# Up projection with the norm on its input from the fourth channel block on, taps read from PSUM, all low parts on VectorE

**Profile.** The page is one execution under the profiler, slowest core; times in us unless marked ns, Lnnn a source line. Parts: engine busy times, 40 slices in busy tenths (PEclk is TensorE's granted clock), DMA queues, the critical chain, the costliest instruction groups (busy, mean ns, idle before and its releaser), DMA issues.

```text
span 635.1 us, 10829 instructions; the slowest of 8 cores (624.4 to 635.1 us)
## 1 busy us (share of the span) xinstructions
PE 567.1 (89%) x3900; PEld 525.3 (83%) x3900; DVE 465.9 (73%) x733; ACT 368.1 (58%) x677; POOL 257.1 (40%) x353
## 2 busy tenths in 40 slices
PE   3788889999999999999988889768899899989996
PEld 2687688898988989898988878668898888988885
DVE  2367775777767766677778888897999999995444
ACT  4485667566675566755465667544656556554333
POOL 2102354426234362443325844562556566552000
PEclk9998899999999999999998889978999999999999
DMA  6871132102311023110034112817654454554511
GB/s 163 246 235 37 44 119 84 51 2 71 129 34 35 2 99 100 35 70 1 2 103 150 33 51 84 265 35 224 244 177 152 141 172 153 172 187 146 197 61 67
DMA packets 30324, 69.44 MB, mean 109 GB/s; under 512 B 2752, under 2 KB 13248, under 8 KB 30272
## 3 DMA queue, kind: packets, MB, share of 16 engines
q1 hardware_dynamic: 30272, 68.76, 34.0%
HBM read 67.70 MB, written 1.05 MB: 108 GB/s over the span
## 4 chain that ended last, share of the span: by engine, by line
PE 34%; DVE 32%; issue 12%; ACT 11%; DMA 8%; POOL 1%; SPq 1%; DVEq 0%; ACTq 0%; POOLq 0%
DVE stick L979 6%; DVE conv L1221 5%; PE pj_ps L1654 5%; PE z_ps L1654 5%; PE pj_ps L1388 5%; PE pj_ps L1390 4%; PE pj_ps L1389 4%; DVE up_lo L1062 3%; PE o_ps L1556 3%; DVE wT L992 3%; ACT z_ps L655 2%; DMA xn<-in_x_rows 2%; ACT conv L846 2%; DMA w_st<-in_w_k 2%; PE wT_ps L1534 2%
## 5 line engine op out<-in xcount | busy, mean ns | idle before, releaser
L1276 POOL TENSOR_TENSOR weight<-beta,stick 128x512 f32<-128x512 f32 (+2 forms) x71 | 72.6, 1023 | 175.2 <-DVE stick L979 89.7
L979 DVE TENSOR_TENSOR_SCAN stick<-z_ps,carry,beta 128x256 f32<-128x256 f32 (+1 forms) x128 | 86.8, 719 | 21.4 <-ACT z_ps L655 21.0
L1221 DVE SCALAR_TENSOR_TENSOR conv<-x_own,cols,conv 128x256 f32<-128x256 f32 x88 | 84.4, 961 | 9.0 <-ACT conv L846 7.4
L1388 PE MATMUL pj_ps<-x_hi,wk_hi 128*128 128x256 f32 x224 | 65.1, 290 | 0.0
L1388 PE MATMUL pj_ps<-wv_hi,x_hi 128*128 128x512 f32 x128 | 53.0, 414 | 12.4 <-DVE wv_lo L877 12.4
L1390 PE MATMUL pj_ps<-x_hi,wk_lo 128*128 128x256 f32 x224 | 63.3, 283 | 0.0
L1389 PE MATMUL pj_ps<-x_lo,wk_hi 128*128 128x256 f32 x224 | 63.3, 283 | 0.0
L1259 POOL TENSOR_TENSOR x_lo<-x_f,x_hi 128x512 fp32r<-128x512 f32 (+2 forms) x32 | 38.7, 1212 | 56.4 <-ACT x_hi L591 56.4
L1556 PE MATMUL o_ps<-wT,v_both 128*128 128x256 f32 (+1 forms) x256 | 39.9, 299 | 15.4 <-DVE wT L992 15.4
L654 ACT ACTIVATE beta<-z_ps 128x512 f32<-128x512 f32 (+1 forms) x64 | 37.4, 584 | 24.1 <-PE z_ps L1515 23.2
L1389 PE MATMUL pj_ps<-wv_lo,x_hi 128*128 128x512 f32 x128 | 51.3, 400 | 0.0
(11 more groups left out here) (270 smaller groups left out, 1883.2 us busy)
## 6 DMA issues: line engine op xcount, KB each, us to landing
up_f<-in_w_up SPq DMA_DIRECT2D x30, 512.0 KB, 4.3
xn<-in_x_rows SPq DMA_DIRECT2D x14, 512.0 KB, 3.8
mix<-in_w_up SPq DMA_DIRECT2D x14, 512.0 KB, 4.5
up_f<-in_w_down SPq DMA_DIRECT2D x14, 512.0 KB, 3.7
x_f<-in_xT SPq DMA_DIRECT2D x24, 256.0 KB, 2.6
wo_f<-in_w_out SPq DMA_DIRECT2D x16, 256.0 KB, 3.4
mix<-in_w_down SPq DMA_DIRECT2D x6, 512.0 KB, 3.5
w_st<-in_w_v SPq DMA_DIRECT2D x8, 256.0 KB, 8.1
```

The costliest lines, as they stand in the source:

```text
L979: last = dve.tensor_tensor_scan(stick[u % 2][rows, e, SUB - w:SUB][:, ::-1], rest[:, ::-1], beta[u % 2][rows, e, 0:w], start, ALU.mult, AL ...
L1221: dve.scalar_tensor_tensor(out=conv[j % 2][h][:, :], in0=us(j, h)[:, HALO - back:HALO - back + SUB], scalar=column(w + h * n_ff + j), in1= ...
L1276: pool.tensor_tensor(unit_view(weight[u % 2], u, 0, w), unit_view(beta[u % 2], u, 0, w), unit_view(stick[u % 2], u, SUB - w + 1, w), ALU.m ...
L1388: pe.matmul(bank, w_hi, m_hi, start=first, stop=False)
```

**Old kernel.**

- median of the runs shown: 634.18 us
- profiled execution, span of core 7 (the slowest): 635.1 us
- spans of the eight cores: 624.4 to 635.1 us
- time of the profiled execution beside its span: not listed apart
- TensorE busy (matmul): 567.1 us, 89%
- VectorE busy: 465.9 us, 73%
- ScalarE busy: 368.1 us, 58%
- GpSimd busy: 257.1 us, 40%
- granted TensorE clock, mean: 0.972 on core 7

**Reference program.**

```python
x = x + rmsnorm(mix, norm_mix_post[l])
h = rmsnorm(x, norm_ffn_pre[l])                       # x / rms(x) * gain
up = causal_depthwise_conv(h @ w_up[l], conv_w[l], conv_b[l])   # 3 taps along the tokens
gate, val = up[..., :D_FF], up[..., D_FF:]
f = (jax.nn.silu(gate) * val) @ w_down[l]
x = x + rmsnorm(f, norm_ffn_post[l])
```

**Patch.** From tile j = 3 on (`RAW = 3`) the up projection takes its input with the row factor in it: VectorE makes x2T * gain * r2_b in eight parts (hn_part, two buffers), ScalarE copies the high part (hn_hi), VectorE takes the low part (hn_lo). The results of these tiles need no scaling: ScalarE's first tap and VectorE's two taps read the PSUM banks, and a bank is free after the second tap of VectorE. The tiles 0 to 2 are done as before, with a buffer of their own each for the scaled result.

Around it: the sum of squares stands behind block 3 on TensorE; the low parts of blocks 4 to 6, which stood ahead of the reciprocal on VectorE, stand behind it, two of them among the hn parts; ScalarE's high parts of blocks 4 and 5 stand among its hn copies; the blocks 6 and 7 are multiplied side by side, part by part as hn comes. All low parts of weights from block 4 on are VectorE's; GpSimd keeps those of the blocks 0 to 3, and the products.

```diff
+RAW = 3
+            hn_hi, hn_lo = r_.sb("hn_hi", [P, kc, own], F32R), r_.sb("hn_lo", [P, kc, own], F32R)
...
         def us(j, h):
-            return x_own[:, (j % 2) * 2 + h, :]
+            return x_own[:, 2 * j + h, :]
+        def hn_part(b):
+            return x_own[:, 2 * RAW + b % 2, :]
...
+        def bank_read(j, h):
+            return (u_scaled, 2 * j + h + 1) if j < RAW else (conv_step, 4 * j + 2 * h + 2)
...
             @block.scalar
...
-                high_up(4)
-                high_up(5)
+                for b in range(kc):
+                    act.wait_ge(hn_scaled, b + 1)
+                    act.activation(hn_hi[:, b, :], hn_part(b), ACT.Copy).then_inc(hn_hi_done, 1)
+                    if b in (1, 4):
+                        high_up(4 + b // 4)
                 load_table(ACT.Silu, 2)
                 high_up(6)
                 high_up(7)
...
-                        act.wait_ge(u_scaled, 2 * j + h + 1)
+                        if j < RAW:
+                            act.wait_ge(u_scaled, 2 * j + h + 1)
+                        else:
+                            act.wait_ge(up_done, 2 * j + h + 1)
...
+                        u = us(j, h) if j < RAW else up_bank(j)[:, h * BANK:h * BANK + own]
...
             @block.vector
...
-                low_up(4)
-                low_up(5)
-                low_up(6)
                 invert(r2_b, x2_root, 1, r2_done)
...
+                for b in range(kc):
+                    if b >= 2:
+                        dve.wait_ge(hn_done, b - 1)
+                    dve.scalar_tensor_tensor(out=hn_part(b), in0=x2T[:, b, :], scalar=column(col_ffn + b), in1=r2_b[:, :],
+                                             op0=ALU.mult, op1=ALU.mult).then_inc(hn_scaled, 1)
+                    if b == 0:
+                        scale_u(0)
+                    else:
+                        low_hn(b - 1)
+                    if b in (3, 5):
+                        low_up(4 + b // 5)
+                low_hn(kc - 1)
+                low_up(6)
+                low_up(7)
                 for j in range(n_ff):
+                    if 0 < j < RAW:
+                        scale_u(j)
...
-                            if j >= 1 and h == 0:
-                                low_up(2 * j + 6)
+                            if j >= 1:
+                                low_up(2 * j + h + 6)
...
             @block.gpsimd
...
-                low_up(7)
-                    if j == 1:
-                        low_up(9)
-                    if 2 <= j < n_ff - 3:
-                        low_up(2 * j + 7)
...
             @block.tensor
...
-                pe.wait_ge(x2_sum, n_fold)
-                pe.matmul(z_ps[1][:, 0:own], ones[:, :], mix[:, 0, :], start=True, stop=True).then_inc(ss2_done, 1)
...
-                            pe.wait_ge(u_scaled, 2 * (j - 3) + h + 1)
+                            pe.wait_ge(*bank_read(j - 3, h))
+                        if q == 2 * RAW:
+                            pe.wait_ge(*up_rest(q + 1))
+                            pe.wait_ge(*bank_read(j - 3, 1))
+                            for k in range(kc):
+                                pe.wait_ge(hn_done, k + 1)
+                                for side in range(2):
+                                    m = up_block(q + side, k)
+                                    if k == kc - 1:
+                                        m.then_inc(up_done, 1)
+                            continue
...
+                        if q == FIRST_UP:
+                            pe.wait_ge(x2_sum, n_fold)
+                            pe.matmul(z_ps[1][:, 0:own], ones[:, :], mix[:, 0, :], start=True, stop=True).then_inc(ss2_done, 1)
...
-                pe.wait_ge(u_scaled, 2 * max(j + 1 for j in range(n_ff) if j % 3 == 2))
+                pe.wait_ge(*bank_read(max(j for j in range(n_ff) if j % 3 == 2), 1))
```

More of the change, by code:

```diff
@@ L291, in build @@
             n.sem(x) for x in ("y_done", "x2_done", "x2_sq", "x2_sum", "ss2_done", "x2_root", "r2_done", "u_scaled", "h2_hi_done", "h2_done"))
-        up_in, up_hi_done, first_up_lo, next_up_lo, up_lo_even, up_lo_odd, up_done = n.sems("up_in", 6), n.sem("up_hi_done"), n.sem("first_up_lo"), n.sem("next_up_lo"), n.sem("up_lo_even"), n.sem("up_lo_odd"), n.sem("up_done")
+        up_in, up_hi_done, first_up_lo, later_up_lo, up_done = n.sems("up_in", 6), n.sem("up_hi_done"), n.sem("first_up_lo"), n.sem("later_up_lo"), n.sem("up_done")
+        hn_scaled, hn_hi_done, hn_done = n.sem("hn_scaled"), n.sem("hn_hi_done"), n.sem("hn_done")
         tap_done, conv_step, silu_done, f_done, f_hi_done, f_lo_done = (
@@ L392, in up_rest @@
                 return first_up_lo, q + 1
-            if q < 7:
-                return next_up_lo, q - 3
-            return (up_lo_even, up_lo_odd)[q % 2], (q - 7 - (q + 1) % 2) // 2 + 1
+            return later_up_lo, q - 3
+        def bank_read(j, h):
+            return (u_scaled, 2 * j + h + 1) if j < RAW else (conv_step, 4 * j + 2 * h + 2)
         def up_bank(j):
@@ L842, in _ @@
                     for h in range(2):
-                        act.wait_ge(u_scaled, 2 * j + h + 1)
+                        if j < RAW:
+                            act.wait_ge(u_scaled, 2 * j + h + 1)
+                        else:
+                            act.wait_ge(up_done, 2 * j + h + 1)
                         if j >= 2:
                             act.wait_ge(f_done, j - 1)
-                        act.activation(conv[j % 2][h][:, :], us(j, h)[:, HALO:], ACT.Identity,
+                        u = us(j, h) if j < RAW else up_bank(j)[:, h * BANK:h * BANK + own]
+                        act.activation(conv[j % 2][h][:, :], u[:, HALO:own], ACT.Identity,
                                        scale=column(col_w[2] + h * n_ff + j), bias=column(col_b + h * n_ff + j)).then_inc(tap_done, 1)
@@ L1200, in _, with scale_u, low_hn @@
                     dve.tensor_tensor(mix[:, 0:n, :], mix[:, 0:n, :], mix[:, n:2 * n, :], ALU.add).then_inc(x2_sum, 1)
-                low_up(4)
-                low_up(5)
-                low_up(6)
                 invert(r2_b, x2_root, 1, r2_done)
                 dve.wait_ge(r2_done, 1)
-                for j in range(n_ff):
+                def scale_u(j):
                     for h in range(2):
                         dve.wait_ge(up_done, 2 * j + h + 1)
-                        if j >= 2:
-                            dve.wait_ge(tap_done, 2 * (j - 2) + h + 1)
-                            dve.wait_ge(conv_step, 4 * (j - 2) + 2 * h + 2)
                         dve.tensor_tensor(us(j, h), up_bank(j)[:, h * BANK:h * BANK + own], r2_b[:, :], ALU.mult).then_inc(u_scaled, 1)
+                def low_hn(b):
+                    dve.wait_ge(hn_hi_done, b + 1)
+                    dve.tensor_tensor(hn_lo[:, b, :], hn_part(b), as_f32(hn_hi[:, b, :]), ALU.subtract).then_inc(hn_done, 1)
+                for b in range(kc):
[12 more added lines that the diff above has]
+                low_up(7)
+                for j in range(n_ff):
+                    if 0 < j < RAW:
+                        scale_u(j)
                     for h in range(2):
@@ L1220, in _ @@
                                 dve.wait_ge(conv_step, 4 * j + 2 * h + 1)
-                            dve.scalar_tensor_tensor(out=conv[j % 2][h][:, :], in0=us(j, h)[:, HALO - back:HALO - back + SUB], scalar=column(w + h * n_ff + j),
+                            u = us(j, h) if j < RAW else up_bank(j)[:, h * BANK:h * BANK + own]
+                            dve.scalar_tensor_tensor(out=conv[j % 2][h][:, :], in0=u[:, HALO - back:HALO - back + SUB], scalar=column(w + h * n_ff + j),
                                                      in1=conv[j % 2][h][:, :], op0=ALU.mult, op1=ALU.add).then_inc(conv_step, 1)
                         if j < n_ff - 3:
-                            if j >= 1 and h == 0:
-                                low_up(2 * j + 6)
+                            if j >= 1:
+                                low_up(2 * j + h + 6)
                         elif j < n_ff - 1:
@@ L1611, in up_block @@
                 def up_block(q, k):
+                    tokens = (h2_hi[:, k, :], h2_lo[:, k, :]) if q < 2 * RAW else (hn_hi[:, k, :], hn_lo[:, k, :])
                     return three(up_bank(q // 2)[:, (q % 2) * BANK:(q % 2) * BANK + own], (up_hi[q % 4][:, k, :], up_lo[q % 4][:, k, :]),
-                                 (h2_hi[:, k, :], h2_lo[:, k, :]), k == 0, k == kc - 1)
+                                 tokens, k == 0, k == kc - 1)
                 for q in range(FIRST_UP):
@@ L1627, in _ @@
                         q = 2 * j + h
-                        if q < FIRST_UP:
+                        if q < FIRST_UP or q == 2 * RAW + 1:
                             continue
```

**Effect.** Faster: a run takes 1.1% less time than it did.

The changed kernel is faster by some 1.2%: its ratio to the kernel before is 0.9885, 95% interval 0.9855 to 0.9915, about 7.3 us of 634.5 (5.4 to 9.2). Its runs took 626.56 and 628.15 us; two more, of 638.04 and 641.8, had one die slower than the other and are left out of the ratio. The forecast was 629.2, 5.0 us less. A second set of runs beside some experiments gave 0.9856 (0.9787 to 0.9924).

What follows compares the result with a forecast made beforehand. VectorE, held up by GpSimd's low part, bounds the up loop. Up ends at 451.3 + 110.0 (19 turns) + 1.1 (transposes) + 1.6 (clock) = 564.0; down starts at 564.5, not 569.48: 634.18 - 5.0 = 629.2 us, range 626.3 to 635.3.

Steps and rivals of the forecast that it cites:

- The likeliest case: Up projection: TensorE sets the loop at 5.79 us a turn, the start comes later; 629.2 us in all, chance 0.62.
- scaled inputs and low parts among them: Start, on VectorE: 8 scaled inputs, their 8 low parts, two scalings, low parts of blocks 4 and 5; 10.4 us.
- sum to the start of blocks 6 and 7: Start: from the sum of squares done at 433.90 to blocks 6 and 7 starting at 451.3; 17.4 us.
- TensorE idle ahead of block 4: Start: TensorE waits from 433.9 to 441.4 for block 4's low part; 7.5 us.
- clock charged to blocks 6 and 7: After a wait of 1 to 4 us ahead of blocks 6 and 7: half of a 3.2 us slow-clock stretch, 1.6 us.
- turn: Up loop from j = 3: two weight blocks, one channel tile, at TensorE's pace; 5.79 us instead of 6.43.
- one tap on PSUM: Up loop, VectorE: a tap reading a PSUM bank takes 0.475 us, priced from the nearest row.
- idle ahead of the down projection: End of up: TensorE waits for the second taps of j = 20, 0.5 us after block 43.
- The colder start: Rival at the start: block 3 also runs cold, 630.8 us, or later groups get a second cold stretch, 632.4; chance 0.18.
- VectorE as the bound: Rival in the up loop: PSUM taps held or slow, turns stay 6.43 us, kernel slower at 639.8; chance 0.12.
- Lockstep: Rival at the start: scaled-input passes take 1.4 us instead of 0.9, costing 4 us, 633.2; chance 0.08.
- what can be won in the loop: Up loop: TensorE busy 109.8 of 120 us, so about 10 us can be won.

Runs made afterwards that it cites:

- e8: e4 with 60 extra matmuls that change no result, ahead of TensorE's wait for blocks 6 and 7; 128.5 us from last fold to down projection, ratio 0.9816.
- e4: Changed kernel with the high and low parts of blocks 4 and 5 ahead of the norm; 130.5 us from last fold to down projection, ratio 0.9848.
- e2: Changed kernel with GpSimd making the odd blocks' low parts from block 9 on again; 135.5 us from last fold to down projection, ratio 0.993.
- e1: Kernel before with only the low parts from block 4 on moved to VectorE; 121.6 us from last fold to down projection, ratio 0.9735.
- e3: Changed kernel with the sum of squares ahead of block 3 again; 129.1 us from last fold to down projection, ratio 0.9843.

**Why the prediction was right, and where it was not.**

The likeliest case came, and its mechanism: TensorE is the bound of the loop, and the start pays. The ratio puts the kernel at 626.9 us, 2.3 under the forecast and close to the lower end of the range, 626.3. Step by step, core 5 of the changed kernel:

| step | forecast | measured |
|---|---|---|
| fold to the end of the sum | 2.58 us (431.32 to 433.90) | 2.66 (428.13 to 430.79) |
| sum to the norm | 2.36 | 2.34 (VectorE's first scaled input at 433.13) |
| scaled inputs and low parts among them | 10.4 | 10.1 (433.13 to 443.22) |
| sum to the start of blocks 6 and 7 | 17.4 | 17.0 |
| TensorE idle ahead of block 4 | 7.5 | 7.26 |
| clock charged to blocks 6 and 7 | 1.6 | 0 (1.5 on one core of the second profile) |
| turn | 5.79 | 5.75 |
| one tap on PSUM | 0.475 | 0.481 |
| idle ahead of the down projection | 0.5 | 0.56 |
| saved up to the down projection | 5.0 | 7.2 from core 7 of before (138.2), from which the forecast was made; 6.7 in the mean of the cores |

**The term that was mis-sized is the clock.** I charged 1.6 us because the wait ahead of blocks 6 and 7 might be 1 to 4 us. It was 0.6 to 1.7 us on the eight cores, and the slow stretch lay on block 4, from its start at 438.04 to 442.7. On core 5 (the second row is its first 3.3 us):

```profile
430.80:438.00 7.20, 0.00 (x0) 0.00 (x0) 6.54 (x12) 2.99 (x6) 0.00 (x0) 0.85 0.77 240
438.10:441.40 3.30, 3.30 (x15) 3.30 (x16) 3.03 (x7) 1.68 (x3) 0.00 (x0) 0.50 1.01 384
446.70:447.80 1.10, 0.00 (x0) 0.00 (x0) 1.10 (x2) 0.46 (x1) 0.00 (x0) 1.00 0.00 0
447.90:451.00 3.10, 3.10 (x26) 3.10 (x27) 2.65 (x8) 1.59 (x3) 0.74 (x1) 1.00 0.99 324
```

Because blocks 4 and 5 took 8.1 us, near the 9 that the prediction allowed at half clock, the second wait was short and nothing was lost after it. The stretch was 131.0 us where the forecast has 133.2: 1.6 of the 2.2 are this term, and the other 0.6 are 0.35 in the 19 turns with their transposes and 0.3 in the start, less 0.06 at the end. The price was a little low: e8 against e4 gives 2.0 us for a slow stretch on the path.

That the term came out at nothing is in part luck. In the second profile of the changed kernel one core did wait 2.05 us there and lost 1.5 us. The prediction read one short wait of before that left the clock up (492.1 to 493.7). The same trace has another: TensorE waits 1.86 us from 457.20, and the clock was then 0.50 (459.4 to 462.6, 17 matmuls). The other cores wait 1.84 to 1.86 us at the same place: on cores 1, 4 and 5 the clock fell too, on 0, 2, 3 and 6 it stayed at 1.00 (core 0, 454.4 to 457.6, 27 matmuls). A short wait has no one price in these traces.

**The rivals.** The colder start did not come: block 3 ran at full speed after 1.16 us of idle time. The Trainium skill (TensorE: Matmul & The Clock Gate, "HAM oscillation — how this bites in real kernels") says that a wait for data can make the next group of matmuls start cold; the trace of the changed kernel agrees for the wait of 7.26 us and shows no cold start after those of 0.5 to 1.7. VectorE as the bound did not come either: e2 shows that taps on PSUM are not held, and e1 that even taps on SBUF fit once GpSimd's low part is gone. (That rival's sum leaves out the 1.1 us of transposes and the 0.5 at the end that the forecast has; with them its break-even is a turn of 6.05, not 6.14, and its time 641.4, not 639.8.) Lockstep did not come: a scaled input follows its neighbour after 0.86 us (434.21, 435.06, 435.92), beside the forecast 0.9.

**What the prediction did not ask.** It showed that the hold came from GpSimd's low part, and then priced the change as a whole. It never worked out VectorE's turn with that part alone moved: four taps, two low parts and two scalings. From the rows of before, with the scaling's 0.43 for a tap too, 4 x 0.43 + 2 x 1.22 + 2 x 0.43 and 0.3 of waiting are 5.3, which is what e1 took from turn to turn, and under TensorE's 5.75. So the norm on the input and the taps on PSUM gain nothing in the loop, because TensorE is the bound with or without them, and they bring the start: 9.05 us of idle time on core 5 against 0.81 on e1's core 3, and 2.1 us lost to the half clock in blocks 4 and 5, less 1.0 us by which block 3 began ahead of the fold's end: 9.4, beside the 9.3 by which the stretches differ. The forecast was right about this change, and still missed that the rest of it takes back 9 of the 16 us that one part wins. e1 beats both kernels.

The prediction also set what can be won in the loop at about 10 us, since TensorE is busy 109.8 of 120 us in the earlier trace rows. But a busy TensorE is not TensorE at its pace: the 871 matmuls of that row, at the 0.1196 us that the prediction read, are 104.2 us, which leaves 15.8, and e1 won 16.0 in the whole stretch.

**What to carry to other kernels.**

When a trace names the operation that holds the bound engine, price that one move alone before pricing the whole change: here it was worth 16 us, and the rest of the change cost 9 of them. A norm that is moved from behind a matmul to ahead of it puts its whole chain (sum, root, reciprocal, split) into TensorE's path, and is only worth it where what it saves afterwards is on the path too. And if TensorE must wait, look at what runs right after the wait: a slow clock is free on work that would wait anyway, and cost some 2 us here on work that sets the end.

**What the runs showed of the hardware.**

- A VectorE operation with two SBUF inputs and a GpSimd operation wait for each other in both directions, and the waiting one is shown as busy: GpSimd's product 0.74 us alone and 1.48 to 1.60 behind a VectorE low part, VectorE's low part 1.22 alone and up to 3.4 behind GpSimd's, the 88 taps 84.4 us before and 43.8 in e1. With one input in PSUM VectorE is not held (0.99 us for two taps inside a GpSimd low part).
- The same idle time does not have the same price. After 1.84 to 1.86 us ahead of the same block of the kernel before, TensorE's clock fell to 0.50 on four cores and stayed at 1.00 on the other four; after 2.53 us in e2 it fell on five cores and stayed at 1.00 on core 2. After 4.37 us (e3), 7.26 (changed) and 8.3 (e4) it was 0.50 on every core, and the matmuls behind ran slow for 3.4 to 6.1 us in the changed kernel and e4.
- Matmuls of no use in TensorE's wait gave back 2.0 us (e8 against e4).
